# Sharing one half-masked unit between two query tiles in stick-breaking attention, and a narrower latent projection

## What was changed

A head now has five units. The tokens of a core are laid out anew: partitions 0 to 63 of tile 1 hold the latest 64 tokens, 64 to 127 the ones before them. One unit, X, holds chunk 3 of the latest 64 tokens on partitions 0 to 63 and chunk 1 of tile 0's later 64 tokens on partitions 64 to 127. The rest of tile 1 (chunks 2, 1, 0) starts its scan from the column that X left on partitions 0 to 63 and from 1.0 on the others, and unit B (tile 0, chunk 0) the other way round; GpSimd makes these two columns by a multiply and add with 0 and 1. X of the next head goes ahead of B. X has four score matmuls and a mask, and eight value matmuls of 128 columns after one that clears the accumulator. ScalarE makes keep before it copies a high part, no longer after. In the latent attention, value matmuls of key blocks 9 to 15 cover the whole of tile 1. Apart from this, the latent job of the key stage has 288 columns: the swapped rotary columns are no longer projected but read from the other half, in four VectorE operations where there were two.

```diff
-LATW = KV_RANK + 2 * ROPE
+LATW = KV_RANK + ROPE
...
-                own.step(nc.vector.tensor_tensor(lat[:, :, KV_RANK:LATW], lat[:, :, KV_RANK:LATW], table[:, :, :], ALU.mult))
-                own.step(nc.vector.tensor_tensor(lat[:, :, KV_RANK:KV_RANK + ROPE], lat[:, :, KV_RANK:KV_RANK + ROPE], lat[:, :, KV_RANK + ROPE:LATW], ALU.add))
+                half = ROPE // 2
+                nc.vector.tensor_tensor(turned_rope[:, :, 0:half], lat[:, :, KV_RANK + half:LATW], table[:, :, ROPE:ROPE + half], ALU.mult)
+                own.step(nc.vector.tensor_tensor(turned_rope[:, :, half:ROPE], lat[:, :, KV_RANK:KV_RANK + half], table[:, :, ROPE + half:2 * ROPE], ALU.mult))
+                own.step(nc.vector.tensor_tensor(lat[:, :, KV_RANK:LATW], lat[:, :, KV_RANK:LATW], table[:, :, 0:ROPE], ALU.mult))
+                own.step(nc.vector.tensor_tensor(lat[:, :, KV_RANK:LATW], lat[:, :, KV_RANK:LATW], turned_rope[:, :, :], ALU.add))
...
-    UNITS = [(h, tile, j) for h in range(HEADS) for tile in (1, 0) for j in range(2 * tile + 1, -1, -1)]
-    PER_HEAD = 6
+    CROSS, BOTTOM, TOP = range(3)
+    X, B = "X", "B"
+    UNITS = [(0, X)]
+    for head in range(HEADS):
+        UNITS += [(head, j) for j in (2, 1, 0)]
+        if head + 1 < HEADS:
+            UNITS.append((head + 1, X))
+        UNITS.append((head, B))
     N = len(UNITS)
-    HALF = SEQ // 2
+    FIRST_OF = [UNITS.index((h, X)) for h in range(HEADS)]
+    LAST_OF = [UNITS.index((h, B)) for h in range(HEADS)]
+    STEP = TG
+    HALF = P // 2
...
+        left_x, left_a, left_b = (s.sb(n, [P, count * STEP + 1]) for n, count in (("left_x", 1), ("left_a", 3), ("left_b", 1)))
+        half = s.sb("half", [P, 2])
...
+        def left_of(n):
+
+            _, kind = UNITS[n]
+            if kind == X:
+                return left_x, 0
+            if kind == B:
+                return left_b, 0
+            return left_a, kind * STEP
...
+            act.wait_ge(table_made, 2)
             for k in range(N + Y_LOW + 1):
+                n = k - KEEP
+                if 0 <= n < N:
+                    act.wait_ge(z_done, n + 1)
+                    at_least(act, left_made, n - KEEP_RING + 1)
+                    nc.scalar.activation(keep[:, n % KEEP_RING, :], ps_z[:, n % Z_BANKS, :], ACT.Sigmoid, scale=-SB_SCALE).then_inc(keep_made, 1)
                 n = k - HIGH
                 if 0 <= n < N:
                     act.wait_ge(turned, n + 1)
                     nc.scalar.activation(split[:, n % SPLIT_RING, :, 0, :], ps_t[:, n % T_BANKS, :, :], ACT.Copy).then_inc(high_made, 1)
...
+                    if kind == X:
+                        at_least(dve, edge_made, 2 * h)
+                    elif kind == B:
+                        dve.wait_ge(edge_made, 2 * h + 2)
+                    else:
+                        dve.wait_ge(edge_made, 2 * h + 1)
                     at_least(dve, left_made, n)
-                    at_least(dve, w_made, n - PER_HEAD + 2)
+                    if (h - 1, kind) in UNITS:
+                        at_least(dve, w_made, UNITS.index((h - 1, kind)) + 1)
+                    if kind == 1 and h:
+                        dve.wait_ge(w_made, UNITS.index((h - 1, 0)) + 1)
                     kept = keep[:, n % KEEP_RING, :][:, ::-1]
-                    nc.vector.tensor_tensor_scan(left[:, 1 - tile, at:end][:, ::-1], kept, kept, left[:, 1 - tile, end:end + 1], ALU.mult, ALU.bypass).then_inc(left_made, 1)
+                    nc.vector.tensor_tensor_scan(to[:, at:at + STEP][:, ::-1], kept, kept, to[:, at + STEP:at + STEP + 1], ALU.mult, ALU.bypass).then_inc(left_made, 1)
...
+            nc.gpsimd.memset(left_x[:, STEP:STEP + 1], 1.0).then_inc(ones_made, 1)
+            pool.wait_ge(half_made, 1)
+            for k in range(MUL, N + MUL):
+                n = k - MUL
+                if 0 <= n < N:
+                    h, kind = UNITS[n]
+                    from_, at = left_of(n)
+                    pool.wait_ge(left_made, n + 1)
+                    if kind == X:
+                        at_least(pool, w_made, UNITS.index((h - 1, 2)) + 1 if h else 0)
+                        nc.gpsimd.tensor_scalar(left_a[:, 3 * STEP:3 * STEP + 1], left_x[:, 0:1], half[:, 0:1], half[:, 1:2], ALU.mult, ALU.add).then_inc(edge_made, 1)
+                    elif kind == 2:
+                        at_least(pool, w_made, LAST_OF[h - 1] + 1 if h else 0)
+                        nc.gpsimd.tensor_scalar(left_b[:, STEP:STEP + 1], left_x[:, 0:1], half[:, 1:2], half[:, 0:1], ALU.mult, ALU.add).then_inc(edge_made, 1)
+                    pool.wait_ge(sig_made, n + 1)
+                    if n < 2:
+                        pool.wait_ge(mask_made, 1)
+                    at_least(pool, turned, n - W_RING + 1)
+                    nc.gpsimd.tensor_tensor(w[:, n % W_RING, :], sig[:, n % SIG_RING, :], from_[:, at + 1:at + STEP + 1], ALU.mult).then_inc(w_made, 1)
...
+            def masked(out, variant):
+                ident = mask[:, TG + variant * P:TG + (variant + 1) * P]
+                return pe.matmul(out, ident, mask[:, 0:TG], start=False, stop=True, skip_group_check=True)
+
             def scores(n):
-                h, tile, j = UNITS[n]
+                h, kind = UNITS[n]
                 pe.wait_ge(k_loaded[h % KEY_RING], 16 * (h // KEY_RING + 1))
                 at_least(pe, sig_made, n - Z_BANKS + 1)
                 out = ps_z[:, n % Z_BANKS, :]
-                key = head_keys(R, L, h)[:, j * TG:(j + 1) * TG]
+                keys = head_keys(R, L, h)
+                if kind == X:
+                    for part in range(2):
+                        pe.matmul(out, sq[:, h, part * OWN:part * OWN + P], keys[:, TG:2 * TG], start=part == 0, stop=False, skip_group_check=True)
+                    for part in range(2):
+                        at = part * OWN + P
+                        pe.matmul(out[0:HALF, :], sq[:, h, at:at + HALF], keys[:, 3 * TG:4 * TG], start=part == 0, stop=False, skip_group_check=True)
+                    masked(out, CROSS).then_inc(z_done, 1)
+                    return
+                tile, j = (0, 0) if kind == B else (1, kind)
                 for part in range(2):
-                    query = sq[:, h, part * OWN + tile * P:part * OWN + (tile + 1) * P]
-                    mm = pe.matmul(out, query, key, start=part == 0, stop=part == 1 and not masked(n))
-                if masked(n):
-                    mm = pe.matmul(out, ident[:, :], mask[:, j % 2 * TG:(j % 2 + 1) * TG], start=False, stop=True)
+                    at = part * OWN + tile * P
+                    mm = pe.matmul(out, sq[:, h, at:at + P], keys[:, j * TG:(j + 1) * TG], start=part == 0, stop=part == 1 and kind in (0, 1), skip_group_check=True)
+                if kind == B:
+                    mm = masked(out, TOP)
+                elif kind == 2:
+                    mm = masked(out, BOTTOM)
                 mm.then_inc(z_done, 1)
...
-                if n % PER_HEAD == 0:
+                out = ps_y[:, h % 2, :, :, :]
+                if kind == X:
                     at_least(pe, y_made, h - 1)
                     pe.wait_ge(v_loaded[h // 2 % VALUE_RING], 16 * (h // 2 // VALUE_RING + 1))
-                out = ps_y[:, h % 2, tile, :, :]
+                    pe.matmul(out, zeros[:, 0:P], zeros[:, :], start=True, stop=False, skip_group_check=True)
+
+                def value(block):
+                    return L["vpair"][:, h // 2 % VALUE_RING, block, (h % 2) * P:(h % 2 + 1) * P]
+
                 for b in range(4):
-                    value = L["vpair"][:, h // 2 % VALUE_RING, 4 * j + b, (h % 2) * P:(h % 2 + 1) * P]
-                    first, last = j == 2 * tile + 1 and b == 0, j == 0 and b == 3
-                    mm = pe.matmul(out, value, split[:, n % SPLIT_RING, b, :, :], start=first, stop=last, skip_group_check=True)
+                    weights = split[:, n % SPLIT_RING, b, :, :]
+                    if kind == X:
+                        pe.matmul(out[:, 1, :, 0:HALF], value(12 + b), weights[:, :, 0:HALF], start=False, stop=False, skip_group_check=True)
+                        mm = pe.matmul(out[:, 0, :, HALF:P], value(4 + b), weights[:, :, HALF:P], start=False, stop=False, skip_group_check=True)
+                    else:
+                        tile, j = (0, 0) if kind == B else (1, kind)
+                        mm = pe.matmul(out[:, tile, :, :], value(4 * j + b), weights, start=False, stop=kind == B and b == 3, skip_group_check=True)
                 mm.then_inc(pv_done, 1)
...
-                        qs = slice(16 * kb, OWN)
+                        qs = slice(min(16 * kb, P), OWN)
...
+def own_tokens(core):
+
+    tokens = np.arange(core, SEQ, CORES)
+    return np.concatenate([tokens[:P], tokens[P + P // 2:], tokens[P:P + P // 2]])
...
-    strict = np.where(np.arange(SEQ // 2)[None, :] < CORES * p[:, None] + core, 0.0, MASKED)
+    strict = np.where(np.arange(TG)[None, :] < CORES * (p % (P // 2))[:, None] + core, 0.0, MASKED)
```

(92 more changed lines are left out.)

## The computation

```python
h = layer_norm(x) * (1 + scale1) + shift1            # x (2048, 1024); shift, scale, gate from c_act @ w_ada
sb_q, sb_k, sb_v, c_q, c_kv, k_rope = split(h @ w_in)  # 3 x 512, 384, 256, 32 columns
# stick-breaking group, 8 heads of 64, query t, key s:
z = einsum('bqhd,bkhd->bhqk', sb_q, sb_k) * 64 ** -0.5
strict = s_idx[None, :] < t_idx[:, None]
log_keep = where(strict, log_sigmoid(-z), 0)
log_later = cumsum(log_keep, axis=3, reverse=True) - log_keep
w = where(strict, exp(log_sigmoid(z) + log_later), 0);  sb_y = w @ sb_v
# latent group, 8 heads: keys and values from rms_norm(c_kv) @ w_ukv, one rotary key shared by the heads
k_rot = apply_rope(k_rope)                           # [x1*cos - x2*sin, x2*cos + x1*sin]
mla_y = softmax(scores, chunk-causal) @ mla_v
x = layer_norm(alpha * x + (1 + gate1) * (concat(sb_y, mla_y) @ w_o))
x = layer_norm(alpha * x + (1 + gate2) * (square(relu(h2 @ w_up)) @ w_down))
```

## Baseline

| | before |
|---|---|
| median of 3 runs (lowest, highest) | 951.36 us (949.9, 1002.74) |
| the profiled execution, its slowest core's span | 950.85 us, 949.3 us |
| busy over the span: TensorE, VectorE, ScalarE, GpSimd | 784.3, 559.4, 404.4, 277.1 us |
| first and last scan of the stick-breaking stage start at | 460.7 us, 573.1 us |
| busy in 550 to 560 us (stick-breaking): TensorE, VectorE, ScalarE, GpSimd | 7.14, 9.86, 7.32, 4.22 us |
| busy in 180 to 240 us (key stage): TensorE, VectorE | 59.26, 42.47 us |
| GpSimd's product of sig and the scan | 48 times, mean 1265 ns |

### One profiled run, no edit

The page is one execution under the profiler, slowest core; times in us unless marked ns, Lnnn a source line. Parts: engine busy times, 40 slices in busy tenths (PEclk is TensorE's granted clock), DMA queues, the critical chain, the costliest instruction groups (busy, mean ns, idle before and its releaser), DMA issues. The chain is left out here.

```text
span 949.3 us, 14217 instructions; the slowest of 8 cores (935.1 to 949.3 us)
## 1 busy us (share of the span) xinstructions
PE 784.3 (83%) x4380; PEld 675.8 (71%) x4380; DVE 559.4 (59%) x813; ACT 404.4 (43%) x719; POOL 277.1 (29%) x159
## 2 busy tenths in 40 slices
PE   3569888999999998775687666899984798999993
PEld 3559768888987986575565554777773697999992
DVE  4552684577378375444699995777746436333335
ACT  1142234125124215443676762666643354555540
POOL 0154213014012105430464441000046665444420
PEclk9999989999999999797699997999998799999997
DMA  8945788358457377766996523452068454566501
GB/s 256 291 102 153 191 229 248 120 184 267 140 188 253 118 225 245 235 216 219 282 291 237 178 90 115 152 179 89 2 210 270 140 177 135 187 198 192 178 1 45
DMA packets 90201, 171.46 MB, mean 181 GB/s; under 512 B 4080, under 2 KB 55184, under 8 KB 87952
## 3 DMA queue, kind: packets, MB, share of 16 engines
q1 hardware_dynamic: 90128, 170.56, 57.4%
HBM read 129.38 MB, written 41.16 MB: 180 GB/s over the span
## 5 line engine op out<-in xcount | busy, mean ns | idle before, releaser
L1532 POOL TENSOR_TENSOR f_up_l<-f_up_raw,f_up_h 128x2048 fp32r<-128x2048 f32 x16 | 74.8, 4677 | 91.8 <-ACT f_up_h L1486 91.8
L1107 DVE TENSOR_TENSOR_SCAN s_left<-s_keep,s_left 128x512 f32<-128x512 f32 x48 | 81.9, 1707 | 3.0 <-ACT s_keep L1079 2.7
L1132 POOL TENSOR_TENSOR s_w<-s_sig,s_left 128x512 f32<-128x512 f32 x48 | 60.4, 1265 | 65.7 <-DVE s_left L1107 43.4
L1608 DVE TENSOR_TENSOR f_a_l<-f_act,f_a_h 128x256 fp32r<-128x256 f32 x32 | 29.0, 908 | 84.2 <-ACT f_a_h L1520 84.1
L669 POOL TENSOR_TENSOR r_hq<-k_h_f,k_h_h 128x512 fp32r<-128x512 f32 (+1 forms) x40 | 48.7, 1234 | 91.6 <-ACT k_h_h L563 91.5
L105 PE MATMUL f_ps_u<-r_wk,f_up_h 128*128 128x256 f32 x256 | 73.2, 286 | 0.1
L106 PE MATMUL f_ps_u<-r_wk,f_up_l 128*128 128x256 f32 x256 | 73.0, 285 | 0.0
L107 PE MATMUL f_ps_u<-r_wk,f_up_h 128*128 128x256 f32 x256 | 73.0, 285 | 0.0
L1571 DVE TENSOR_TENSOR f_down_l<-r_down_raw,f_down_h 128x2048 fp32r<-128x2048 f32 x18 | 47.6, 2645 | 38.9 <-ACT f_down_h L1491 38.9
L105 PE MATMUL k_ps<-k_h_h,k_wk_h 128*128 128x512 f32 (+1 forms) x160 | 59.8, 374 | 1.8 <-POOL r_hq L669 1.8
L107 PE MATMUL k_ps<-r_hq,k_wk_h 128*128 128x512 f32 (+1 forms) x160 | 59.5, 372 | 0.0
(11 more groups left out here) (255 smaller groups left out, 2285.2 us busy)
## 6 DMA issues: line engine op xcount, KB each, us to landing
a_raw<-w_ada SPq DMA_DIRECT2D x32, 512.0 KB, 5.0
k_scratch<-k_keys SPq DMA_DIRECT2D x32, 512.0 KB, 4.6
v_scratch<-k_vals SPq DMA_DIRECT2D x32, 512.0 KB, 4.7
l_vpair<-v_scratch SPq DMA_DIRECT2D x8, 2048.0 KB, 11.2
f_up_raw<-w_up SPq DMA_DIRECT2D x16, 1024.0 KB, 7.0
r_down_raw<-w_down SPq DMA_DIRECT2D x16, 1024.0 KB, 5.1
a_x<-x SPq DMA_DIRECT2D x16, 512.0 KB, 8.6
b_raw<-w_ada SPq DMA_DIRECT2D x8, 1024.0 KB, 21.7
```

Of the source, the lines that this page charges most:

```text
L1107: nc.vector.tensor_tensor_scan(left[:, 1 - tile, at:end][:, ::-1], kept, kept, left[:, 1 - tile, end:end + 1], ALU.mult, ALU.bypass).then_ ...
L1132: nc.gpsimd.tensor_tensor(w[:, n % W_RING, :], sig[:, n % SIG_RING, :], left[:, 1 - tile, j * TG + 1:(j + 1) * TG + 1], ALU.mult).then_inc ...
L1532: nc.gpsimd.tensor_tensor(up_l[:, i % SLOTS, :, :], up_raw[:, i % SLOTS, :, :], up_h[:, i % SLOTS, :, :].bitcast(F32), ALU.subtract).then_ ...
L1608: nc.vector.tensor_tensor(a_l[:, f % 3, :], act2[:, f % 2, :], a_h[:, f % 3, :].bitcast(F32), ALU.subtract).then_inc(al_made, 1)
```

## Forecast, written ahead of the run

VectorE was taken to pace the stick-breaking stage, and TensorE to wait for nothing in the key stage. From 951.4 us, minus 19.3 and 4.5, plus 1 for a stall, came 928.6, say 928 us, between 920 and 939.

## Timing with the edit

Run time went down by 2.7%.

The changed kernel takes 924.76 us (four runs, 924.03 to 927.11), the kernel before 951.36 us in the three runs that it is compared with (949.9 to 952.81). The ratio is 0.9725, with a 95% interval of 0.9696 to 0.9753: 26.6 us or 2.7% faster. A few executions of these kernels take 3 to 7% longer, most of them seen to run with the cores of one die at a lower granted clock, and the times and ratios here leave them out (one of 1002.74 us of the kernel before, with which its median is 952.09 us).

The account below looks back on a forecast made before the run.

Parts of the forecast that it names:

- VectorE paces the stage: Stick-breaking stage: VectorE sets the pace at 2.418 us a unit (scan 1.758, split 0.660); 48 to 40 units saves 19.3 us.
- The two small sums of a head: Stick-breaking stage: the two small sums per head stay, so no saving was counted for them.
- The unit that two tiles share: Stick-breaking stage: the shared unit needs about 2.9 us of TensorE, the head's other four about 2 us each; three buffers should suffice.
- The wider value matmuls of the latent attention: Latent heads: wider value rows cost nothing, since narrow rows are paced at 0.11 us whatever their width.
- GpSimd hands the last column of the shared scan to the two tiles: Stick-breaking stage: new start columns are needed one or more units later, except in the first head: one stall, about 1 us.
- The strongest way to a slower kernel: Stick-breaking stage: hand-over or heavier TensorE unit stalls VectorE 3 us or more per head, 28 us, giving 955 us; no separate chance.
- The narrower latent job: Key stage: 32 columns less in 384 matmuls saves 5.3 us of TensorE, 4.5 counted because the first token group waits for inputs.

## Review

### Why the prediction was right

The forecast was 928 us between 920 and 939, faster by over 2%. The measured 924.76 us lies inside, against 951.36 us before. The main cause is what was forecast: VectorE is busy for 95% of the stick-breaking stage, and the change takes eight of 48 units (one head, one tile of queries, one chunk of keys) from it, each with a scan and a subtraction. With the latent job put back to 320 columns, so that the five units per head stood alone, this stage still took 103.4 us against 122.3 us before: 18.9 us of gain from the units alone.

- *VectorE paces the stage, at 2.418 us per unit, so eight units give 19.3 us.* The pace is right, the price a little too high, and that the two come so close is in part luck. One matmul more per unit made TensorE 7.5 us busier and the stage no longer (103.3 us); one memset more per unit on VectorE made the stage 4.1 us longer. Putting back ScalarE's order changed nothing (103.45 us). The forecast took the scan's mean from a part of the stage, 1.758 us; over all 48 it is 1.707 us. And it added up durations that overlap: before, a subtraction of 0.66 us starts at 506.84 us and the next scan at 507.42 us. With no time counted twice, a unit kept VectorE of core 1 busy for 2.22 us, so eight are 17.8 us. On the median core VectorE's busy time fell by 17.7 us (115.8 to 98.1 us) and its idle time by 1.2 us (6.5 to 5.3 us), a term that the forecast had at nothing. Together they make the measured 18.9 us.
- *The two small sums of a head stay as they were.* Wrong, and cancelled. The second sum went from 483 to 863 ns, 3.0 us in eight heads. The scans became shorter, from 1.707 to 1.633 us, 3.0 us in 40. That the two cancel is luck. Both fit the turn-taking of VectorE and GpSimd that is described below.
- *The unit that two tiles share is heavier on TensorE, but the buffers carry it, since narrow matmuls start 0.11 us apart.* Right: 0.11 to 0.12 us in the shared unit, and VectorE waited only 0.2 us for the high parts. The wider value matmuls of the latent attention cost nothing that shows either: from its first score to the output projection it was 117.35 us and then 117.4 us. No run changed them alone.
- *GpSimd hands the last column of the shared scan to the two tiles, and this stalls VectorE once, by 1 us.* Right: 0.7 us, once. With the hand-over left out the stage took 103.95 us, no less than with it. The strongest way to a slower kernel, a stall of 3 us in each head, did not happen: the column is needed at least one unit later in all heads but the first.
- *The narrower latent job gives 4.5 us of a possible 5.3 us.* Right within what these runs resolve: with 320 columns alone put back, the key stage took 348.8 us, against a median of 344.5 us in six kernels with 288, and the first scan started 4.35 us later than their median. The reason for counting less than 5.3 us, that the first group of tokens waits for its inputs, was not tested.

The terms as measured make 18.9 + 4.3 = 23.2 us; the time fell by 26.6 us. The rest of about 3 us isn't explained by a part of the change. It lies in the key stage of the profiled execution of the kernel before, which took 352.05 us where the same 320 columns took 348.8 us in the experiment. From 62 to 130 us, inside that stage, the granted clock of the median core was 0.92 in the first and 0.97 in the second; how much of the 3 us goes with it isn't shown. The kernel before itself took 951.36 us in one set of runs and 947.75 and 947.2 us in two others. The kernels with one matmul more and with ScalarE's order put back, whose stages equal those of the changed kernel, have ratios of 0.9768 and 0.9783, 22 and 21 us. Whether the change by itself is worth 27 or 22 us stays open.

### What to carry to other kernels

Where one engine is busy nearly all the time in a stage, count its instructions. Packing two half-empty tiles on opposite partitions took away whole instructions here, and the matmuls and hand-overs that it added on other engines cost nothing, since those engines had room and the results were needed a step later. Take the price of an instruction from the whole stage, by the distance of starts, and with its neighbour running: in this kernel the durations overlap, and a part of them belongs to another engine. A saving beside the pacing engine can still count, if the two hold each other up: with half of GpSimd's product left out, the stage was 9.9 us shorter.

### What the runs showed of the hardware

A scan on VectorE and GpSimd's product of two tiles (the sigmoid times the scan) hold each other up. Timelines of VectorE and GpSimd, core 1 before; the product starts first, takes 1.09 us, and the scan takes 1.87 us:

```profile
505.04 1.87 DVE L1107 TENSOR_TENSOR_SCAN s_left<-s_keep,s_left 128x512 f32<-128x512 f32 x1
506.84 0.66 DVE L1111 TENSOR_TENSOR s_split<-s_ps_t,s_split 128x512 fp32r<-128x512 f32 x1
507.42 1.87 DVE L1107 TENSOR_TENSOR_SCAN s_left<-s_keep,s_left 128x512 f32<-128x512 f32 x1
```

```profile
504.74 1.09 POOL L1132 TENSOR_TENSOR s_w<-s_sig,s_left 128x512 f32<-128x512 f32 x1 [1.28 <-PE s_ps_t L1154]
507.12 1.09 POOL L1132 TENSOR_TENSOR s_w<-s_sig,s_left 128x512 f32<-128x512 f32 x1 [1.29 <-PE s_ps_t L1154]
```

The same two engines, a stretch of core 1 after; here the scan starts first, three products take 6.07 us, and the scans 1.27 to 1.47 us:

```profile
499.46 1.27 DVE L1143 TENSOR_TENSOR_SCAN s_left_a<-s_keep,s_left_a 128x512 f32<-128x512 f32 x1
500.65 0.66 DVE L1147 TENSOR_TENSOR s_split<-s_ps_t,s_split 128x512 fp32r<-128x512 f32 x1
501.23 1.46 DVE L1143 TENSOR_TENSOR_SCAN s_left_a<-s_keep,s_left_a 128x512 f32<-128x512 f32 x1
...
503.20 1.47 DVE L1143 TENSOR_TENSOR_SCAN s_left_x<-s_keep,s_left_x 128x512 f32<-128x512 f32 x1
...
507.92 1.25 DVE L1154 TENSOR_TENSOR r_y<-s_y_sum 64x256 f32<-64x256 f32 x1
```

```profile
499.19 0.34 POOL L1172 TENSOR_SCALAR s_left_b<-s_left_x,s_half 128x1 f32<-128x1 f32 x1 [1.77 <-DVE s_left_a L1143]
499.49 6.07 POOL L1177 TENSOR_TENSOR s_w<-s_sig,s_left_a 128x512 f32<-128x512 f32 x3
505.55 1.24 POOL L1169 TENSOR_SCALAR s_left_a<-s_left_x,s_half 128x1 f32<-128x1 f32 x1
```

Whoever is later is held up. In the first stretch the scan comes second and pays 0.6 us (1.87 against 1.27). In the second GpSimd comes second and pays; even its operation on one column, 0.34 us alone, takes 1.24 us there. The sum of a head (`r_y`) pays in the same way behind a product: 1.25 us, where it takes 0.42 us at its shortest. The subtraction, which has only one of its two inputs in SBUF, takes 0.66 us in both.

Both orders occur in both kernels. Before, the scan took over 1.6 us in 32 of its 48 times on core 1, and GpSimd paid (2.0 us for a product) only in the first two heads; after, in 17 of 40; with the hand-over left out, in 25 of 40. So the small operations of the hand-over seem to move GpSimd behind the scan in some heads. That is read from these counts and was not tested by itself.

The Trainium skill, page "SBUF — State Buffer", section "Who interferes with whom", says that a VectorE instruction with two SBUF inputs contends with a GpSimd instruction that reads SBUF, that one with a single SBUF input does not (outside the modes that use both ports), and that issue order decides who blocks. By that rule these are two phases of the same lock, and the trace agrees in both: 1.87 and 1.09 us when GpSimd is first, 1.27 to 1.47 and about 2.0 us (6.07 us for three) when the scan is first, and 0.66 us for the subtraction beside either. The size is less than that of a full block: the scan at 505.04 us paid 0.6 us, though the product beside it ended 0.79 us after the scan's start.

So GpSimd's share of the span, 29% before and 31% after, told nothing of what it cost VectorE. What was not tried is a kernel in which GpSimd always comes second.
